# Filling one of fourteen expert weight slots by two transfers of 120 and 8 rows

## The diff under test

A unit that goes to slot 6 is brought by two transfers on the same queue, the first of rows 0 to 119 and the second of rows 120 to 127. Each raises the slot's semaphore by 16, so TensorE waits there for multiples of 32. The other thirteen slots are filled as before. 24 of the 336 units go to slot 6.

```diff
--- before.py
+++ after.py
@@ -51,6 +51,7 @@
 GD, GE = FFN_DENSE // 256, FFN_EXPERT // 512
 UNITS = 6 * GE
 EXP_SLOTS = 14
+SHORT_SLOT, SHORT = 6, 120
 ROUND = ((0, 4), (1, 3), (0, 3), (1, 2), (2, 4), (1, 2), (2, 3), (3, 7))
 RANK_AT = (0, 6, 2, 5, 1, 3, 4)
 MEMBERS = 1 + max(member for member, _ in ROUND)
@@ -594,8 +595,9 @@
                 slot = (piece.first_unit + u) % EXP_SLOTS
                 kind, i, h = piece_units(piece.groups)[u]
                 unit = expert_units().index((kind, piece.start + i, h))
-                sp.dma_start(eslot[slot], moe_units[ds(expert, 1), unit].rearrange("e p n -> p (e n)")
-                             ).then_inc(efull[slot], 16)
+                rows = moe_units[ds(expert, 1), unit].rearrange("e p n -> p (e n)")
+                for part in ((slice(0, SHORT), slice(SHORT, P)) if slot == SHORT_SLOT else (slice(0, P),)):
+                    sp.dma_start(eslot[slot][part, :], rows[part, :]).then_inc(efull[slot], 16)
 
             for u in range(EXP_SLOTS):
                 if u < ADA_SLOTS:
@@ -1179,8 +1181,9 @@
 
                 def arrived(key):
                     stream = piece.first_unit + AT[key]
+                    landed = 32 if stream % EXP_SLOTS == SHORT_SLOT else 16
                     pe.wait_ge(efull[stream % EXP_SLOTS],
-                               p * (16 * (MEMBERS * UNITS // EXP_SLOTS)) + 16 * (stream // EXP_SLOTS + 1))
+                               p * (landed * (MEMBERS * UNITS // EXP_SLOTS)) + landed * (stream // EXP_SLOTS + 1))
                     return stream % EXP_SLOTS
 
                 def token_step(half):
```

## What the kernel has to compute

```python
D_MODEL = 1024; SEQ = 256; DEPTH = 2
FFN_DENSE = 2816; N_EXPERTS = 8; MOE_TOPK = 2; FFN_EXPERT = 3584

def _swiglu(h, wg, wu, wd):
    return (jax.nn.silu(h @ wg) * (h @ wu)) @ wd

def _moe(h, router_w, router_b, wg, wu, wd):
    logits = (h @ router_w + router_b).astype(jnp.float32)
    top_v, top_i = lax.top_k(logits, MOE_TOPK)
    top_w = jax.nn.softmax(top_v, axis=-1)
    gates = jnp.sum(top_w[..., None] * jax.nn.one_hot(top_i, N_EXPERTS, dtype=jnp.float32), axis=-2)
    out = jnp.zeros_like(h)
    for e in range(N_EXPERTS):
        out = out + gates[..., e:e + 1] * _swiglu(h, wg[e], wu[e], wd[e])
    return out

def reference(x, c, ...):
    for l in range(DEPTH):
        ...
        x = x + g1 * _token_mixer(h, ...)
        h = _rmsnorm(x, norm2_w[l]) * (1.0 + sc2) + sh2
        f = _swiglu(h, ...) if l % 2 == 0 else _moe(h, ...)
        x = x + g2 * f
    return _rmsnorm(x, final_norm_w)
```

## The kernel as it stood

| | before |
|---|---|
| median of 3 runs | 1888.92 us (1885.01 to 1889.63) |
| span of the profiled execution | 1888.6 us |
| TensorE matmuls busy | 1778.0 us, 94% |
| VectorE / ScalarE / GpSimd busy | 483.9 / 276.5 / 353.6 us |
| bytes read from HBM | 537.89 MB, 285 GB/s over the span |
| SyncE's and the other issued transfers (q1) | 490.24 MB in 67824 packets |
| instruction fetches (q8 and q14) | 2.92 MB in 223 packets |
| expert loads, issue to landing, min / median / max | 4.7 / 20.0 / 33.3 us |

### Its profile

One profiled execution on the slowest core, in us unless ns is written; L12 is line 12 of the kernel. 1 busy time (PEld: TensorE's weight loads), 2 busy tenths in 40 slices (PEclk: granted clock), 3 DMA queues, 4 the chain that ended last, 5 costly groups with the idle time before them and its releaser, 6 DMA issues.

```text
span 1888.6 us, 28344 instructions
## 1 busy us (share of the span) xinstructions
PE 1778.0 (94%) x11337; PEld 1307.8 (69%) x11338; DVE 483.9 (26%) x1052; ACT 276.5 (15%) x567; POOL 353.6 (19%) x215
## 2 busy tenths in 40 slices
PE   7999999999999999999999989989999998999896
PEld 4888788778888788888885857565554443444443
DVE  1595535310000286322322001102100100101101
ACT  2104433010000210534011000000000100000001
POOL 2807241569998000000000000000000000000000
PEclk8999999999999999999989999979999999999999
DMA  9745464367765444445458979898998999999994
GB/s 397 259 156 201 151 232 139 129 251 281 266 246 194 177 145 152 134 145 168 178 208 365 416 286 401 346 419 350 418 414 337 412 421 417 419 418 418 416 421 178
DMA packets 86831, 541.92 MB, mean 287 GB/s; under 512 B 8752, under 2 KB 21072, under 8 KB 21840
## 3 DMA queue, kind: packets, MB, share of 16 engines
q1 hardware_dynamic: 67824, 490.24, 65.7%
q0 software_dynamic: 5760, 41.95, 6.0%
q10 hardware_dynamic: 13024, 6.82, 1.2%
HBM read 537.89 MB, written 1.08 MB: 285 GB/s over the span
## 4 chain that ended last, share of the span: by engine, by line
PE 84%; DMA 7%; issue 3%; SPq 2%; DVE 2%; ACT 2%; ACTq 0%; DVEq 0%
PE ps L799 22%; PE ps L1247 12%; PE ps L876 8%; PE ps L893 8%; PE ps L1395 6%; PE ps L1286 6%; PE ps L900 4%; PE ps L1416 3%; PE ps L1325 3%; DMA sq<-in_moe_units 3%; SPq L597 2%; DMA aring<-in_moe_units 2%; DMA misc<-in_moe_units 1%; PE ps L1357 1%; DMA proj<-in_ada_units 1%
## 5 line engine op out<-in xcount | busy, mean ns | idle before, releaser
L799 PE MATMUL ps<-hT,ring 128*128 128x256 f32 x1984 | 438.0, 382 | 1.0 <-ACT hT L1518 1.0
L799 PEld LDWEIGHTS ps<-hT,ring 128*128 128x128 f32 x1984 | 376.7, 191 | 56.1 <-issue 5.1
L701 POOL TENSOR_TENSOR aring<-aring,ccol 128x2048 f32<-128x2048 f32 x40 | 144.5, 3612 | 208.8 <-DVE scan L1941 65.8
L707 POOL TENSOR_TENSOR aring<-aring 128x1024 f32<-128x1024 f32 x80 | 151.3, 1892 | 6.3
L893 PE MATMUL ps<-hT,ring 128*128 128x256 f32 x672 | 146.7, 379 | 0.0
L1247 PE MATMUL ps<-ring,hT 128*64 128x256 f32 (+2 forms) x1152 | 131.7, 364 | 7.8 <-issue 5.6
L893 PEld LDWEIGHTS ps<-hT,ring 128*128 128x128 f32 x672 | 127.0, 190 | 16.9
L1247 PEld LDWEIGHTS ps<-ring,hT 128*64 128x64 f32 (+2 forms) x1152 | 75.0, 133 | 59.5 <-issue 37.9
L2286 DVE TENSOR_TENSOR proj<-proj,ps 128x256 f32<-128x256 f32 (+2 forms) x28 | 14.6, 521 | 352.5 <-PE ps L1247 352.5
L1926 DVE SCALAR_TENSOR_TENSOR misc<-cpad,par,misc 128x256 f32<-128x256 f32 x240 | 102.7, 507 | 0.0
L876 PE MATMUL ps<-proj,ring 128*128 128x256 f32 x384 | 83.2, 379 | 0.0
(11 more groups left out here) (399 smaller groups left out, 1969.0 us busy)
## 6 DMA issues: line engine op xcount, KB each, us to landing
ring<-in_moe_units SPq DMA_DIRECT2D x144, 1024.0 KB, 19.4
ring<-in_dense_units SPq DMA_DIRECT2D x121, 1024.0 KB, 5.0
aring<-in_moe_units SPq DMA_DIRECT2D x48, 1024.0 KB, 18.8
proj<-in_moe_units SPq DMA_DIRECT2D x48, 1024.0 KB, 20.2
aring<-in_ada_units POOLq DMA_DIRECT2D x40, 1024.0 KB, 6.6
extra<-in_moe_units SPq DMA_DIRECT2D x24, 1024.0 KB, 18.2
scan<-in_moe_units SPq DMA_DIRECT2D x24, 1024.0 KB, 21.2
misc<-in_moe_units SPq DMA_DIRECT2D x24, 1024.0 KB, 21.6
```

Source lines behind the costliest of these rows:

```text
L701: last = g.tensor_tensor(w, w, ccol[:, :].unsqueeze(2).broadcast_to([P, KT, 256]), ALU.mult)
L707: last = g.tensor_tensor(dst, w[:, 0:half_k, :], w[:, half_k:2 * half_k, :], ALU.add)
L799: last = mm(ps[:, n % 2, j * SEQ:(j + 1) * SEQ], wide(s)[:, k, j * P:(j + 1) * P], hT[:, k, :], start=(k == 0), stop=(k == KT - 1))
```

## Forecast, written ahead of the run

Expert-weight transfers were taken to bound the end: 12 us gained from the late engine, less 3.5 us for added rows, plus an estimated 3 us of chain waits, took 1888.9 us to 1877.4, forecast as 1878 us, range 1864 to 1894 us.

## Timing with the edit

Slower: a run takes 6.6% more time than it did.

| | before | after |
|---|---|---|
| median | 1888.09 us (4 runs, 1885.01 to 1889.63) | 2013.24 us (4 runs, 2009.06 to 2018.23) |
| ratio | | 1.066, 95% interval 1.0642 to 1.0677 |
| span of the profiled execution | 1888.6 us | 2007.2 us |
| expert loads, issue to landing, min / median / max | 4.7 / 20.0 / 33.3 us | 4.7 / 30.5 / 38.2 us |

A forecast was written before the change was run, and what follows sets the result against it.

The forecast's parts named there:

- Transfers set the end of the expert stage: In the expert stream, transfer engines busy without a break at 417 to 421 GB/s from 1474 to 1840 us set the end.
- The slot's rows are eight for each of fifteen engines, and one row for each of eight others: In slot 6's fills, 120 rows go eight to each of 15 engines, sparing one; eight others get one row more.
- A row costs every engine the same, whichever rows it gets: Over 1474 to 1870 us, an engine's time was taken to change as its row count, from 112 rows a round.
- 7.1% fewer here: The spared engine has eight of 112 rows less in a round of slots, 28 us over the expert stream.
- 0.9% more there: Eight other engines get one row more in a round of slots, 3.5 us over the 396 us to 1870 us.
- the way named as the strongest to a slower kernel: In slot 6's fills, 120 rows on eight engines only, 15 each: 25 us more, 1914 us; slower was given 0.13.
- The spared engine is the late one, worth 12 us: At the stream's end, most engines finish some 12 us before the last; sparing that late engine gains 12 us.
- the case that the late engine is one of the eight: At the stream's end, the late engine gets one row more and loses 3.5 us: 1892 us; same was given 0.27.
- 24 more issues and the second count on the semaphore are hidden: On the expert-load queue, the 24 added issues cost nothing, as the queue waits for slots anyway.

## Looking back

### Why the prediction was wrong

The kernel was forecast at 1878 us, 0.6% faster, and took 2013.2 us, 6.6% slower (ratio 1.066, 1.0642 to 1.0677).

The main cause: the transfer of 120 rows makes the DMA engines' packets slow, its own and those of its neighbours, and most of the packets above 330 ns (6189 of 8632) take over 450 ns, up to twice the usual 309 ns and more. From 944 us on, the 8 KiB packets (one row of a unit each) took 26 us beyond 309 ns for an engine before, and 147 us after; these 121 us are about the size of the loss of 125 us. With the 120 rows brought alone, in one transfer, and the other 8 left out, the kernel took 1998.4 us, 110.5 us above the kernel before. What makes packets slow is the place in SBUF to which the rows go. That is shown for a transfer of 64 rows, with the other half of the unit left out: into partitions 0 to 63 the kernel took 1938.9 us, and with the same source rows into partitions 32 to 95 it took 1865.8 us. For the 120 rows it is inferred from this pair: they give the engines other partitions than 128 rows do, so that engines meet at the same place.

- **Transfers set the end of the expert stage: right.** 121 us of added packet time in each engine went with 125 us of lost time.
- **The slot's rows are eight for each of fifteen engines, and one row for each of eight others: right.** A transfer ends with one packet of 4 bytes from each engine that takes part. Of these, 23 end a fill of the slot where 16 did (168 more for 24 fills), and 15 with the 120 rows alone (8728 small packets in all against 8752).
- **A row costs every engine the same, whichever rows it gets: this step failed.** The whole sum was made of rows: 7.1% fewer here, 0.9% more there, each at the rate of the stage before. It took the load of an engine for its time. The rows stayed few, and the packets became slow: 8632 packets over 330 ns, against 770. It had no term for a packet that gets slower. Even the way named as the strongest to a slower kernel, fifteen rows on each of eight engines for 1914 us, was a count of rows at the old rate, and so it missed too.
- **The spared engine is the late one, worth 12 us: this missed as well.** One engine does end late before the change: at 1861 to 1863 us the DMA share is 0.07, one engine of sixteen. After the change one engine again works alone, from 1971 to 1983 us:

```profile
1971.00:1983.00 12.00, 9.82 (x74) 5.21 (x74) 0.85 (x2) 0.77 (x2) 0.00 (x0) 1.00 0.07 28
```

Around the start of that stretch its packets are (start, us; bytes; ns):

```
1970.571      4    9
1970.577   8192  309
1970.883      4    9
1970.889   8192  309
...
1973.344      4    9
```

Between two closing packets of 4 bytes it moved one row, and after it eight: it got one of the 8 rows of the last fill, and seven units were still to come. So it is one of the eight that were given one row more, and not an engine that had less to do: left out of the 120 rows as well, it would have 7 rows less in every round of the slots and would hardly be the last by seven units. That the same engine was the late one before is likely and not shown, as the trace names no engine: in both runs an instruction fetch of 8 KiB and 325 ns (at 1865.95 us before, at 1985.68 us after) stands between two weight rows of the engine that is late. The prediction had named the case that the late engine is one of the eight, at 3.5 us and 1892 us; the slow packets hide whether that size holds.
- **24 more issues and the second count on the semaphore are hidden: right.** With the slot's unit split by columns instead, 128 rows in both transfers, the kernel took 1891.4 us, ratio 1.0018 (1.0000 to 1.0036).

What is not shown is which engine writes which partitions in the 120-row transfer. That its rows go to the engines in order, eight at a time, is argued from the two runs with 64 rows, which came out as rows in order would have them: of their 41088 packets of 8 KiB, 3821 took 450 to 700 ns with partitions 0 to 63, and 268 with 32 to 95. No transfer on fifteen engines was run in which none of them would meet, so an effect of the number fifteen by itself is not excluded. Nor was a form tried that spares the late engine and lets no engines meet.

### What to carry to other kernels

When a transfer is cut by rows, the cost is set by where its rows land as well as by how many an engine gets: cut it by columns (ratio 1.0018 here), or choose the partitions so that engines don't meet (64 rows into 32 to 95 ran at 415 GB/s over 226 us, into 0 to 63 at 374, with falls to 242). In these profiles, DMA engines that were all busy at a lower rate had slower packets and not fewer; the time of one packet, 309 ns or some 600, told it at once. In a queue that was full, one odd transfer in fourteen was enough, since it also slowed the ordinary transfers around it (328 more slow packets a fill, where the fill has 128).

### What the runs showed of the hardware

- The damage is larger than the transfer. With the 120 rows alone, each fill of 120 packets had 309 more packets above 330 ns than before, and the loss was 4.6 us a fill (110.5 / 24), twice the 2.3 us that its own packets at 600 ns would cost. With the 8 rows too, the first 13 fills put the stream of units 30.5 us behind that of the kernel before, 2.3 us each, where the engines had idle time left (DMA share 0.89 from 944 to 1474 us before the change). The last 11, in the full queue, put it 88.6 us further behind, 8.1 us each.
- Engines run far apart at the end. When the others had brought their rows of the last unit, the last engine still had three units to bring before the change (from 1861.0 to 1870.4 us) and seven after it (from 1970.9 to 1990.1 us).
- TensorE's granted clock fell to 0.50, the 1.2 GHz level, from 1652 to 1664 us of the run after, behind a stretch (1644 to 1652 us, clock 0.71) in which TensorE was busy for 3.86 of 8 us. In the same 8 us of the run before it was busy throughout, at 1.00. Over the whole span the matmuls were busy for 1818.0 us after the change and 1778.0 us before, at a mean clock of 0.954 and 0.974.
